# The mixers of the first two tiles placed ahead of both feed-forward parts, in an eight-core hybrid decoder block

**Profile.** The page is one execution under the profiler, slowest core; times in us unless marked ns, Lnnn a source line. Parts: engine busy times, 40 slices in busy tenths (PEclk is TensorE's granted clock), DMA queues, the critical chain, the costliest instruction groups (busy, mean ns, idle before and its releaser), DMA issues.

```text
span 2777.1 us, 41232 instructions; the slowest of 8 cores (2770.6 to 2777.1 us)
## 1 busy us (share of the span) xinstructions
PE 2523.8 (91%) x14675; PEld 1388.8 (50%) x14800; DVE 1275.2 (46%) x2196; ACT 1295.8 (47%) x2580; POOL 213.6 (8%) x252
## 2 busy tenths in 40 slices
PE   2888849699999999999999999999999999999997
PEld 1444424345545555555555555555554555555553
DVE  2566404244534544544445445354453454454443
ACT  3675433145445446435535534534544544543532
POOL 2331001001001000100100100100100100000010
PEclk9999969799999999999999999999999999999999
DMA  9999999974564564554555556456456447456343
GB/s 177 158 205 134 214 143 211 172 249 158 178 241 152 182 221 166 196 200 177 194 191 197 181 190 214 163 193 228 143 191 224 163 167 250 153 187 218 141 169 135
DMA packets 114707, 515.58 MB, mean 186 GB/s; under 512 B 9169, under 2 KB 48155, under 8 KB 66516
## 3 DMA queue, kind: packets, MB, share of 16 engines
q1 hardware_dynamic: 65998, 442.71, 46.3%
q0 software_dynamic: 48368, 69.97, 16.3%
q10 hardware_dynamic: 150, 0.26, 0.0%
HBM read 534.11 MB, written 55.61 MB: 212 GB/s over the span
## 4 chain that ended last, share of the span: by engine, by line
PE 75%; issue 9%; ACT 7%; DVE 3%; DMA 3%; another core or an unknown queue 2%; POOL 1%; SPq 0%; DVEq 0%; POOLq 0%; ACTq 0%
PE ps L365 37%; PE ps L390 15%; PE ps L407 15%; PE ps L429 2%; ACT rs L759 1%; DMA wsc<-w_in 1%; ACT xn L961 1%; DMA wsl<-wsc 1%; DVE ks L1268 1%; PE ps L655 1%; PE ps L654 1%; PE ps L555 1%; POOL wsc L1358 1%; DVE kt L1098 1%
## 5 line engine op out<-in xcount | busy, mean ns | idle before, releaser
L365 PE MATMUL ps<-Fm,wsl 128*128 128x384 bf16 (+1 forms) x5280 | 878.8, 328 | 31.7 <-DMA wsl<-wsc 30.1
L365 PEld LDWEIGHTS ps<-Fm,wsl 128*128 128x128 bf16 x5280 | 515.9, 98 | 390.4 <-issue 43.2
L390 PE MATMUL ps<-wsl,Fu 128*128 128x512 bf16 x2047 | 459.3, 379 | 3.7 <-issue 0.3
L365 PE MATMUL ps<-Fu,wsl 128*128 128x384 bf16 x2112 | 362.2, 331 | 0.0
L1039 ACT ACTIVATE a_e<-ps,colv 128x384 f32<-128x384 f32 x242 | 162.4, 671 | 368.4 <-PE ps L365 368.4
L390 PEld LDWEIGHTS ps<-wsl,Fu 128*128 128x128 bf16 x2112 | 205.7, 98 | 237.4 <-issue 0.5
L1319 DVE SCALAR_TENSOR_TENSOR a_e<-ps,colv,a_e 128x384 f32<-128x384 f32 x242 | 148.4, 613 | 310.6 <-ACT a_e L1039 310.1
L365 PEld LDWEIGHTS ps<-Fu,wsl 128*128 128x128 bf16 x2112 | 209.1, 99 | 145.6 <-issue 10.0
L407 PE MATMUL ps<-wsl,sg 128*128 128x512 bf16 x1034 | 228.7, 379 | 7.0 <-DMA wsl<-wsc 4.4
L970 ACT ACTIVATE sg<-ps 128x384 bf16<-128x384 f32 x176 | 85.3, 491 | 280.9 <-PE ps L365 280.7
L407 PEld LDWEIGHTS ps<-wsl,sg 128*128 128x128 bf16 x1056 | 103.1, 98 | 129.6 <-issue 9.5
(11 more groups left out here) (168 smaller groups left out, 2750.9 us busy)
## 6 DMA issues: line engine op xcount, KB each, us to landing
wsl<-wsc SPq DMA_DIRECT2D x374, 1024.0 KB, 5.9
wsl<-wsc SPq DMA_DIRECT2D x22, 768.0 KB, 6.2
y<-hb POOLq DMA_DIRECT2D x11, 1536.0 KB, 8.7
px<-xp SPq DMA_DIRECT2D x7, 2048.0 KB, 21.3
wsc<-w_in POOLq DMA_DIRECT2D x14, 1024.0 KB, 50.9
hb<-xf POOLq DMA_DIRECT2D x9, 1536.0 KB, 11.1
wsl<-wsc SPq DMA_DIRECT2D x22, 512.0 KB, 3.7
wsc<-w_up POOLq DMA_DIRECT2D x10, 1024.0 KB, 176.3
```

The source lines that it names most:

```text
L365: ins = pe.matmul(psb[u.b][:, 0:TT], wp[:, k, jc * 128:(jc + 1) * 128], src[:, k, 0:TT], start=(k == 0), stop=(k == 7))
L390: ins = pe.matmul(psb[u.b][:, 0:512], srcf[:, kc, b * 128:(b + 1) * 128], wp[:, kc, :], start=(kc == 0), stop=(kc == 7))
```

**Starting point.**

| what | value |
|---|---|
| median of 3 runs | 2783.02 us (2776.54 to 3196.42) |
| the profiled execution, its time | 2778.63 us |
| its span on the slowest core (core 4) | 2777.1 us |
| TensorE busy, share of the span | 2523.8 us (91%) |
| TensorE busy in 300 to 600 us, in steps of 50 us | 37.51, 13.04, 49.32, 34.16, 33.81, 45.62 us |
| granted TensorE clock in the same steps | 0.92, 0.57, 1.00, 0.86, 0.83, 1.00 |
| DMA share in the same steps | 1.02, 1.03, 1.02, 1.03, 0.98, 0.73 |
| DMA share in 1000 to 1200 us | 0.56, 0.51 |
| last matrix product of the first tile ends, by the chain | 578.3 us |
| the same of the second tile (period of a tile) | 796.2 us (217.9 us) |
| output projection of the mixer of the second tile ends | about 696 us |
| last down-projection piece of the first tile lands, by the chain | about 564 us |
| GpSimd's issues of casts | 3.4 to 383.8 us, 39 in all |

**Reference program.**

```python
u = rms_norm(h, norm_mix_g[l])
proj = u @ w_in[l]
q, k, v, r, a_lr, c_in, g_gla, g_conf = jnp.split(proj, pts, axis=-1)
log_a = jax.nn.log_sigmoid((a_lr @ w_alpha_up[l] + b_alpha[l]).astype(jnp.float32)) / GATE_TAU
...
o = gla_chunked(qh, kh, vh, ah)[:, :, META_PAD:]
o = rms_norm(o.transpose(0, 2, 1, 3), gla_norm_g[l].reshape(GLA_HEADS, GLA_DVH))
o = o.reshape(B, L, GLA_DV) * jax.nn.silu(r)
br_gla = o @ w_gla_o[l]
c1, c2 = jnp.split(c_in, 2, axis=-1)
c = c1 * jax.nn.sigmoid(c2)
c = causal_dwconv(c, conf_dw_w[l], conf_dw_b[l])          # 31 taps
c = layer_norm(c, conf_ln_g[l], conf_ln_b[l])
br_conf = jax.nn.silu(c) @ w_conf_o[l]
merged = jax.nn.sigmoid(g_gla) * br_gla + jax.nn.sigmoid(g_conf) * br_conf
h = h + merged @ w_out[l]
u = rms_norm(h, norm_ffn_g[l])
a, bv = jnp.split(u @ w_up[l], 2, axis=-1)
a = causal_dwconv(a, ffn_dw_w[l], ffn_dw_b[l])            # 3 taps
h = h + (jax.nn.silu(a) * bv) @ w_down[l]
...
return rms_norm(h, final_norm_g)[:, N_META:]
```

**Modification.** The two parts of a tile become stages (M the mixer, F the feed-forward part), which all engines run in the order M0, M1, F0, F1, M2, F2, M3, F3 and so on. GpSimd issues 5 of the 20 groups of casts at other places: one ahead of the end of the prefix, three in M0 and one in M1. The small vectors come as one packed array of rows, in one DMA, in place of 19 small ones. The norm of tile 0 ahead of its feed-forward part stands behind M1, that of tile 1 is spread over the feed-forward part of tile 0; the head of tile 2 stands between the two halves of the down-projection of tile 1. The attention scores stand behind the first block of r instead of ahead of it, and the first product of the next tile's decays stands inside the last piece of the first half of the down-projection. The scaling of the attention output on ScalarE stands behind the first convolution norm.

```diff
+    SCHED = [('M', 0), ('M', 1), ('F', 0), ('F', 1)] + [(part, ti) for ti in range(2, NFULL) for part in 'MF']
+
+    def stage_names(part, ti):
         names = [nm for nm in full_names[1:] if nm not in v_names]
-        at_v = names.index(('ua', 0))
-        return names[:at_v] + (v_names if ti + 1 < NFULL else []) + names[at_v:]
+        at = names.index(('ua', 0))
+        if part == 'M':
+            return names[:at] + (v_names if ti != 1 and ti + 1 < NFULL else [])
+        at_dn = names.index(('dn', 1, 0))
+        return names[at:at_dn] + (v_names if ti == 1 else []) + names[at_dn:]
...
                     for k0 in range(0, nk, 4):
+                        if ahead is not None and kbase + nk == nk_all and k0 == 4:
+                            ahead()
...
-                for b in range(NB):
-                    gla_scores(b)
-                    kT_block(g, b)
-                r_proj(0)
...
+                    r_proj(0, all_scores)
+                    gla_out(0)
...
+                    if ti == 0:
+                        decay_in(1, TT)
+                        decay_out(1, TT)
+                        v_half(1, 0)
+                        v_half(1, 1)
...
+                        decays = gg == 0 and 2 <= ti < NFULL - 1
+                        as_group(('dn', g, gg), gg, [('dn', gg, kp) for kp in range(3)], act_src, NB, [8, 8, 6],
+                                 (lambda: decay_in(g + 1, TT)) if decays else None)
+                        if decays:
+                            decay_out(g + 1, TT)
+                        if gg == 0 and ti == 1:
+                            head_transposes(2)
+                            decay_in(2, TT)
+                            decay_out(2, TT)
+                            v_half(2, 0)
+                            v_half(2, 1)
...
-            for r_, nr, n_, src in vrows:
-                act.dma_start(out=vecs[r_:r_ + nr, 0, 0:n_], in_=src).then_inc(cst_in, 16)
...
+            sp.dma_start(out=vecs[0:NROW, 0, :], in_=rows_d[:, :]).then_inc(cst_in, 16)
...
-            for gi in range(3 + NPT + NPT // 2, ncast):
-                cast(gi)
+            late = 3 + NPT + NPT // 2
+            cast(late)
             pool.wait_ge(*prefix_over())
-            for ti in range(NFULL):
+            for part, ti in SCHED:
...
+                        ins.then_inc(xo_pool, 1)
+                    if ti < 2:
+                        cast(late + 1 + 3 * ti)
+                    for m in range(8):
+                        pool.tensor_tensor(Fm[1][:, m, 0:TT], mtmp[:, m % 2, 0:TT], sg1[:, m, 0:TT],
+                                           ALU.add)._wait_ge(*empty('co', g, m)).then_inc(mg_done, 1)
+                    if ti == 0:
+                        cast(late + 2)
+                        cast(late + 3)
```

More of the change, by code:

```diff
@@ L78, in build_program @@
     w_dn = dt("w_down", [DFF, D], F32, "ExternalInput")
[L79 to L85, removed]
+    final_g = dt("final_norm_g", [1, D], F32, "ExternalInput")
+    rows_d = dt("rows", [NROW, D], F32, "ExternalInput")
     tf_d = dt("conv_tf", [128, 2 * NR], F32, "ExternalInput")
@@ L314, in build_program @@
         vecs = hb[1]
[L315 to L325, removed]
         def full(*name):
@@ L384, in ws_chunks, with as_blocks @@
                         piece_done(u)
-            def as_blocks(tag, g, gg, wp, srcf, nb):
+            def as_blocks(tag, g, gg, wp, srcf, nb, then=None):
                 for b in range(nb):
+                    if b == 1 and then is not None:
+                        then()
                     u = take(tag, g, gg, b)
@@ L395, in tensor_program, with as_group @@
             halves = {'n': 0}
-            def as_group(tag, g, names, srcf, nb, nks):
+            def as_group(tag, g, names, srcf, nb, nks, ahead=None):
                 us = [take(*tag, b, hold=True) for b in range(nb)]
@@ L588, in head_transposes @@
             def head_transposes(ti):
-                transposes('tru', ti, NB, (xn_done, 2 * NB * ti + (0 if ti else NB)))
-            for ti in range(NFULL):
+                transposes('tru', ti, NB, (xn_done, {0: NB, 2: 5 * NB}.get(ti, 2 * NB * ti)))
+            for part, ti in SCHED:
                 g = ti
                 TT = TTM
-                if ti == 0:
+                if part == 'M' and ti == 0:
                     head_transposes(0)
@@ L597, in tensor_program @@
                     p_state()
-                    alpha_proj(0, TT)
+                    decay_in(0, TT)
+                    decay_out(0, TT)
                     v_half(0, 0)
                     v_half(0, 1)
[L601 to L613, removed]
-                        for h in range(4):
[L615 to L647, removed]
+                if part == 'M':
+                    ws_chunks('k', g, range(4), Fu, TT)
+                    ws_chunks('q', g, range(4), Fu, TT)
+                    def r_proj(gg, then=None):
+                        as_blocks('r', g, gg, piece(('r', gg)), Fu, NB, then)
+                    def c_proj(nm, gg):
+                        as_blocks(nm, g, gg, piece((nm, gg)), Fu, NB)
+                    def gla_scores(b):
+                        sl = slice(b * 128, (b + 1) * 128)
+                        u = take('sc', g, b)
+                        if b == 0:
+                            for h in range(4):
+                                wait_drained('k', g, h)
+                                wait_drained('q', g, h)
+                        for h in range(4):
+                            ins = pe.matmul(psb[u.b][:, h * 128:(h + 1) * 128], kt[:, h, sl], qt[:, h, sl],
+                                            start=True, stop=True)
+                        ins.then_inc(filled[u.b], 1)
+                    def gla_out(b):
+                        sl = slice(b * 128, (b + 1) * 128)
+                        blk = NB * g + b
+                        us = [take('o', blk, 0, hold=True), take('o', blk, 1, hold=True)]
+                        pe.wait_ge(*((Sbf_done, 4 * blk) if blk else (Sbf0_done, 4)))
+                        wait_drained('sc', g, b)
+                        wait_drained('v', g, 0, b)
+                        wait_drained('v', g, 1, b)
+                        for h in range(4):
+                            u = us[h // 2]
+                            oc = slice((h % 2) * 256, (h % 2 + 1) * 256)
+                            pe.matmul(psb[u.b][:, oc], qt[:, h, sl], Sbf[:, h, :], start=True, stop=False)
+                            ins = pe.matmul(psb[u.b][:, oc], sTs[:, b, h * 128:(h + 1) * 128],
+                                            vt[:, b, h * 256:(h + 1) * 256], start=False, stop=True)
+                            if h % 2 == 1:
+                                ins.then_inc(filled[u.b], 1)
+                        state_block(g, b)
+                        P.free(us[0])
+                        P.free(us[1])
+                    def conv_to(b):
+                        blk = NB * g + b
+                        if blk == 0:
+                            pe.wait_ge(tab_in, 32)
+                            pe.wait_ge(c0_done, 1)
+                        for m in range(2):
+                            for n_ in range(2):
+                                u = take('cf', blk, m, n_)
+                                if m == 0:
+                                    wait_drained('c1', g, n_, b)
+                                cols = slice(n_ * 512, (n_ + 1) * 512)
+                                rows = slice(m * MR, (m + 1) * MR)
+                                pe.matmul(psb[u.b][0:MR, :], Td[:, 0, rows], cb[:, blk % 4, cols], start=True, stop=False)
+                                pe.matmul(psb[u.b][0:MR, :], Td[:, 1, rows], cb[:, (blk + 3) % 4, cols], start=False,
+                                          stop=True).then_inc(filled[u.b], 1)
+                    def conv_from(b):
+                        blk = NB * g + b
+                        if blk == 0:
+                            pe.wait_ge(bias_in, 32)
@@ L655, in conv_to @@
-                            pe.matmul(psb[u.b][0:MR, :], Td[:, 1, rows], cb[:, (blk + 3) % 4, cols], start=False,
+                            wait_drained('cf', blk, 0, n_)
+                            pe.matmul(psb[u.b][:, :], Ti[:, 0, :], Yb[blk % 2][:, 0, cols], start=True, stop=False)
+                            wait_drained('cf', blk, 1, n_)
+                            pe.matmul(psb[u.b][:, :], Ti[0:MR, 1, :], Yb[blk % 2][0:MR, 1, cols], start=False,
                                       stop=True).then_inc(filled[u.b], 1)
[L658 to L669, removed]
@@ L687, in tensor_program @@
[L687 to L695, removed]
-                u = U['cy', NB * g + NB - 1, 1]
-                transposes('ctr', g, NB, (drained[u.b], u.n + 1), xc)
@@ L734, in act_src, with all_scores @@
-                def act_src(kc, b):
-                    if b == 0:
-                        wait_drained('ub', g, kc)
-                    return actT(kc)
```

(191 more changed lines are left out.)

582 lines of the change are left out of this document (312 added, 270 removed).

**Estimate beforehand.** GpSimd's cast issue and late pieces, with DMA full from 50 to 550 us, bound the first tile, TensorE later ones; 60 + 22 - 10 = 72 us gives 2711 us, the clock some 3 us more: 2708 us, range 2670 to 2745.

**After the run.** Change in run time: -3.5%.

The changed kernel takes 2681.36 us (median of 4 runs, 2677.87 to 2684.75), the kernel before 2779.36 us beside it (median of 3 runs, 2776.54 to 2783.02). The ratio is 0.9648, with a 95% interval of 0.9635 to 0.9661: 98 us, or 3.5%, faster. The forecast was 2708 us in a range of 2670 to 2745 us.

What follows compares the result with a forecast made beforehand.

Steps and rivals of the forecast that it cites:

- The first tiles: First two tiles: 60 us gained from order and casts, less about 10 us for heads of tiles 1 and 2.
- 82 us of waits: First tile: TensorE waits 47.3 us on GpSimd stuck issuing casts, then 34.5 us for pieces just landed.
- Its own sum: Both mixers and first feed-forward part end near 648 us instead of 696 us: 48 us gained.
- its upper bound: First tile: up to 82 us gained if less of the second mixer's loading collides with the casts.
- the landing of the last down-projection piece: Tile 0's feed-forward weights: last piece lands near 564 + 70 = 634 us.
- The price of the collision: First 600 us: second mixer's 21 MB load beside the casts at 3.4 us per MB, 70 us of DMA time.
- The head of the third tile: Heads of tiles 1 and 2, no longer woven in, together cost about 10 us.
- The later tiles: Scores behind r and early decay product save 2.5 us in each of 9 tiles, 22 us.
- the wait of 1.9 us for VectorE's `ks`: Later tiles: scores behind r and early decay product hide most of this wait and one of 0.8 us.
- The early decay product: Later tiles: with the scores behind r, it hides most of 1.9 + 0.8 us of waits.
- 3 us for the clock: Fewer stretches at a low clock (0.57 in 350 to 400 us) give some 3 us more.
- Slower by a stall of the late casts: First tile: late casts wait behind loads, stalling its feed-forward part over 100 us, to 2810 us; chance of slower 0.02.

**Why the prediction was right in direction and range, and which term was mis-sized.**

**The main cause.** Two independent things, of about equal size, make up most of the 98 us. The first is the new order of the stages, which gives TensorE the second mixer to do while the DMA engines are still full with casting the feed-forward weights. With the order and the packed rows alone the kernel took 2744.98 us beside 2784.84 us: 40 us. The second is the set of small moves, which take pauses of TensorE out of every tile. With the moves alone the kernel took 2739.26 us beside the same 2784.84 us, 46 us less, and every middle tile 214.15 us in place of 217.9 us. Both together, with the casts in front, took 2694.6 us beside 2778.4 us: 84 us. The placement of the last casts gave the other 14 us.

The traces show where each of them acts. These are means of all eight cores, read from VectorE's last additions of a tile, in us:

| kernel | second tile done | from there to the end |
|---|---|---|
| before | 797.2 | 1975.9 |
| new order and packed rows alone | 761.6 | 1975.7 |
| small moves alone | 797.9 | 1936.5 |
| all of these, casts in front | 752.0 | 1936.6 |
| the changed kernel | 739.3 | 1935.8 |

The order, with the packed rows, acts on the first two tiles alone, and the moves on the later ones.

**Which parts need each other.** The small moves and the order do not, as far as the runs show: 40 and 46 us apart, 84 us together. In the table the second tile is done 9.6 us earlier with both than with the order alone, but these two kernels ran on different chips, and GpSimd issues its last cast at 375.8 us in the one and at 383.0 us in the other (means of the cores), so that most of the 9.6 us is not the moves' doing. The placement of the casts does need the order: without it, it changed nothing (2779.1 us, ratio 1.0002), and with it, it gave 14 us.

**The first tiles: forecast 60 us less 10 us, measured 54.3 us.** The prediction held that of 82 us of waits not all comes back, because the second mixer's loads compete with the casts. That was right. Its own sum gave 48 us, its upper bound was 82 us, and the 60 us between them were a choice. Both mixers and the first feed-forward part ended at 637 us where they ended at 696 us: 59 us. That the choice came so close is in part luck, as some 3 us of it come from an earlier start that was in no term (below). It put the landing of the last down-projection piece of tile 0 at 634 us, and it was 620 us. It put the end of both mixers and the first feed-forward part at 648 us, 11 us too late. The price of the collision was sized at 3.4 us per MB, 70 us for 21 MB, and the landing moved from 564 to 620 us: 56 us, or 2.7 us per MB. That the wait of 47.3 us on GpSimd was no loss of its own was implied by the sum of 48 us, though not by the upper bound of 82 us. The run with the casts placed otherwise in the old order shows it: the wait was gone, and the time the same.

**The tail of that term.** The head of the third tile, no longer woven in, was priced with that of the second at 10 us. The feed-forward part of the second tile took 105.4 us in the changed kernel. Before, 100 us lie between the end of its mixer's output projection (about 696 us) and its end, and two products of the next tile's values, 10.4 us, were within them as they are in the 105.4 us. So this head cost some 5 us, and the 59 us became the 54 us measured. The second tile's head was not measured by itself.

**The later tiles: forecast 22 us, measured 44.4 us** (40.1 us on the mean of the cores). This is the term that was mis-sized. The prediction took 2.5 us a tile from scores and decays, in 9 tiles. The middle tiles gained 3.7 us each. Three steps of it failed:

- It gave the wait of 1.9 us for VectorE's `ks` ahead of the convolution output to the scores behind r. It belongs to ScalarE's order. With only the scaling put back ahead of the convolution norm the wait returned and the period rose by 2.2 us. The diff had this move and the prediction priced no effect of it.
- What the scores behind r do save, it did not price: with them put back alone the period was 215.5 us, 1.35 us more. They take out a wait of 0.8 us on q, which the rows ahead of the prediction did not hold, and a pause of 0.26 us, put down to issue. The early decay product, which was to save 0.8 us, saved about 0.2 us, by what the two other moves leave of 3.75 us: TensorE now waits 0.7 us at the next product, for VectorE's addition that frees a bank. It was not run by itself.
- It read the period of a tile as one number. Three of the eight middle tiles before held one or two stretches of 3.4 us at 1.2 GHz and were 1.6 to 3.3 us longer. The sum had 3 us for the clock, read from the first tile. The middle tiles alone gave 7 us.

The last tile gave 7.4 us (213.5 to 206.1 us). It was not taken apart further; the mean granted clock from the end of the tenth tile on was 0.94 before and 0.97 in the changed kernel, so part of it is the clock.

**The packed rows.** The decay product of tile 0 starts at 254.1 us, 257.4 us before. This 3.4 us at the start was in no term. On every core of the five kernels with the packed rows the first cast lands at 23 to 26 us, and on every core of the three without them at 27 to 29 us. The new order of the stages changes nothing ahead of the first tile, so the start is what is left; the change also moves the rows ahead of the other small loads there, and neither was run by itself.

**Slower by a stall of the late casts**, the strongest way to the other side, did not come: the feed-forward part of tile 0 waited 23.5 us in all for pieces, not 100 us.

**What to carry to other kernels.**

When a phase is bound by DMA, a wait on the engine that issues the transfers need not be the loss (here the 47.3 us could be taken out and the time stayed); look at what the consumer could do meanwhile, and bring forward work whose data are already there. Before summing waits of a profile, split them into a phase where data set the pace, in which a shorter compute path showed no gain here, and phases where TensorE does, in which each microsecond a tile counts as many times as there are tiles. In each engine's program, look for a long operation that nobody waits for ahead of a short one that the bottleneck waits for: putting eight scalings of 3.3 us behind two operations of 0.3 us together was worth about 30 us of 2710 us here. Compare times taken on one chip: the same kernel differed by 6 us between two, and that was enough to make two parts of the gain look as if they needed each other.

**What the runs showed of the hardware that was not expected.**

A pause of about 2 us in a tile cost more than itself. In four kernels TensorE pauses 1.9 us and then, 7 to 9 us later, 1.7 us in each tile: the kernel before, the same with its last casts placed otherwise, the one with only the new order and the packed rows, and the one with the scaling put back. In their middle tiles the record of the clock has stretches of 3.4 us at 1.2 GHz, in two or three of the eight middle tiles of a core in the first three kernels, and in five to seven with the scaling back. Over all cores there are 113 of them, and each begins within 1.7 us of the end of one of these two pauses. Each lengthened its tile by about 1.6 us. In the other four kernels (the changed one, and those with the casts in front, with the scores put back and with the small moves alone) the longest pause in a middle tile is 1.3 us, and no middle tile of any core has such a stretch. Why it falls in some of the tiles with the same pauses and not in others stays open.
